# Identity products in TensorE's waits between the modulation chunks of layer 0, and the last modulation row copied ahead of a weight split

**Profile.** The page is one execution under the profiler, slowest core; times in us unless marked ns, Lnnn a source line. Parts: engine busy times, 40 slices in busy tenths (PEclk is TensorE's granted clock), DMA queues, the critical chain, the costliest instruction groups (busy, mean ns, idle before and its releaser), DMA issues.

```text
span 2103.5 us, 36156 instructions
## 1 busy us (share of the span) xinstructions
PE 2028.7 (96%) x13906; PEld 1791.6 (85%) x13906; DVE 1360.9 (65%) x2114; ACT 1019.0 (48%) x2014; POOL 162.6 (8%) x174
## 2 busy tenths in 40 slices
PE   6999998999999999999998999999999999999998
PEld 5899666888788888879966999999998999888997
DVE  5699687435556555577976667776666555786555
ACT  5475575314432232267556454445833544675443
POOL 0000000000010000100000002223030111000110
PEclk9999999999999999999999999999999999999999
DMA  7322364222222222223245545554312455444553
GB/s 285 121 83 99 120 241 181 93 88 100 80 100 88 92 100 100 100 89 143 91 164 226 180 154 180 181 191 181 111 41 81 160 185 194 180 161 142 190 187 120
DMA packets 40895, 294.54 MB, mean 140 GB/s; under 512 B 4544, under 2 KB 4544, under 8 KB 5456
## 3 DMA queue, kind: packets, MB, share of 16 engines
q1 hardware_dynamic: 40464, 290.73, 38.1%
q0 software_dynamic: 320, 2.26, 0.3%
HBM read 291.93 MB, written 1.05 MB: 139 GB/s over the span
## 4 chain that ended last, share of the span: by engine, by line
PE 87%; DVE 5%; ACT 4%; issue 1%; DMA 1%; SPq 0%; DVEq 0%; ACTq 0%
PE psum L650 21%; PE psum L648 21%; PE psum L649 21%; PE psum L1012 3%; PE psum L1016 3%; PE psum L1013 3%; PE psum L1219 2%; PE psum L886 2%; DVE weights_lo L1956 2%; PE psum L688 1%; PE psum L789 1%; PE psum L689 1%; PE psum L690 1%; PE psum L908 1%; ACT weights_hi L1358 1%
## 5 line engine op out<-in xcount | busy, mean ns | idle before, releaser
L1956 DVE TENSOR_TENSOR weights_lo<-raw_weights,weights_hi 128x2048 fp32r<-128x2048 f32 x225 | 512.6, 2290 | 175.4 <-ACT weights_hi L1358 175.0
L1358 ACT ACTIVATE weights_hi<-raw_weights 128x2048 fp32r<-128x2048 f32 x225 | 429.1, 1910 | 166.0 <-DMA raw_weights<-in_weights 144.8
L2035 DVE SCALAR_TENSOR_TENSOR xT<-psum,mods,xT 128x256 f32<-128x256 f32 x408 | 181.1, 479 | 201.2 <-PE psum L650 197.8
L650 PE MATMUL psum<-h_lo,weights_hi 128*128 128x512 f32 (+1 forms) x832 | 280.0, 337 | 0.0
L649 PE MATMUL psum<-h_hi,weights_lo 128*128 128x512 f32 (+1 forms) x832 | 279.1, 336 | 0.0
L648 PE MATMUL psum<-h_hi,weights_hi 128*128 128x512 f32 (+1 forms) x832 | 278.6, 335 | 0.1
L2830 POOL TENSOR_TENSOR ffsq<-ff 128x256 f32<-128x256 f32 (+1 forms) x128 | 116.3, 910 | 1607.8 <-ACT ff L1445 1124.5
L648 PE MATMUL psum<-weights_hi,h_hi 128*128 128x256 f32 x704 | 197.6, 281 | 0.0
L650 PE MATMUL psum<-weights_hi,h_lo 128*128 128x256 f32 x704 | 195.7, 278 | 0.0
L649 PE MATMUL psum<-weights_lo,h_hi 128*128 128x256 f32 x704 | 195.7, 278 | 0.0
L648 PE MATMUL psum<-g_hi,weights_hi 128*128 128x256 f32 x688 | 193.7, 282 | 0.0
(11 more groups left out here) (423 smaller groups left out, 4279.7 us busy)
## 6 DMA issues: line engine op xcount, KB each, us to landing
raw_weights<-in_weights SPq DMA_DIRECT2D x273, 1024.0 KB, 4.8
staged_x<-in_x_rows SPq DMA_DIRECT2D x1, 2048.0 KB, 9.4
masks<-in_masks POOLq DMA_DIRECT2D x1, 1152.0 KB, 6.8
ln_rows<-in_ln_rows POOLq DMA_DIRECT2D x1, 1024.0 KB, 7.1
out<-outrow SPq DMA_DIRECT2D x4, 256.0 KB, 2.1
rows<-in_rows SPq DMA_DIRECT2D x1, 584.0 KB, 9.8
consts<-in_consts SPq DMA_DIRECT2D x1, 388.0 KB, 3.4
cols<-in_cols SPq DMA_DIRECT2D x1, 306.0 KB, 2.8
```

The costliest lines, as they stand in the source:

```text
L650: last = mm(out, *pair(wh, vl), start=False, stop=i == len(terms) - 1)
L1358: f(w_hi[:, s, :], raw[:, s, :], ACT.Copy).then_inc(hi_done, 1)
L1956: tt_(w_lo[:, s, :], raw[:, s, :], w_hi[:, s, :].bitcast(F32), ALU.subtract).then_inc(lo_done, 1)
L2035: last = stt(xT[:, m, c], b[:, c], mods[:, l, which + m, v:v + 1], xT[:, m, c], ALU.mult, ALU.add)
```

**Old kernel.**

| what | value |
|---|---|
| median of three runs | 2101.63 us (2101.56 to 2103.09) |
| the profiled execution's own time | 2106.15 us |
| span in the profile | 2103.5 us |
| TensorE busy | 2028.7 us, 96% |
| VectorE busy | 1360.9 us, 65% |
| ScalarE busy | 1019.0 us, 48% |
| TensorE in the chain that ended last | 87% of the span |
| TensorE busy from 30 to 40 us | 5.17 us, mean granted clock 0.69 |
| TensorE busy from 40 to 50 us | 10.00 us, mean granted clock 0.79 |

**Task.**

```python
silu_c, silu_cc = silu(c), silu(c_ctx)
for i in range(2):
    mx = (silu_c @ w_ada[i] + b_ada[i])[:, None, :]    # 6 x 1024 columns
    mc = silu_cc @ w_ada[i] + b_ada[i]
    sx1, ax1, gx1, sx2, ax2, gx2 = jnp.split(mx, 6, axis=-1)
    sc1, ac1, gc1, sc2, ac2, gc2 = jnp.split(mc, 6, axis=-1)
    hc = modulate(rmsnorm(h_ctx, norm1_g[i]), sc1, ac1)  # h * (1 + scale) + shift
    hx = modulate(rmsnorm(x, norm1_g[i]), sx1, ax1)
    px = hx @ w_in[i]                                   # the first large product
    ...                                                 # attention, convolution, gates, MLP
...                                                     # the second block
```

**Change tried.**

`keep_warm(n, bank)` is a helper that the kernel has already: it issues n products of the identity with itself into a PSUM bank whose contents are no longer wanted. The change calls it at five more places around the last two modulation chunks: 3 products ahead of chunk 6, 6 ahead of the row-to-column step of row 6, 3 ahead of chunk 7, 4 behind chunk 7 and 4 behind the last row-to-column step. On VectorE, `save_row` of the last row moves from behind the low part of the first large product's weights (`next_lo`) to ahead of it.

```diff
                     for s in range(ADA_FIRST - 1):
+                        if s == ADA_FIRST - 2:
+                            keep_warm(3, 0)
                         modulation(d_bank()[:, 0:CC])
                         if s >= 1:
                             spread_row(s - 1)
...
+                    keep_warm(6, 0)
                     spread_row(ADA_FIRST - 2)
                     t.up("chunk")
+                    keep_warm(3, 0)
                     modulation(d_bank()[:, 0:CC], ada_last)
+                    keep_warm(4, 0)
                     spread_row(ADA_FIRST - 1)
+                    keep_warm(4, 0)
                     t.up("chunk", -2)
...
                     t.up("chunk", ADA_FIRST - 3)
+                    save_row(ADA_FIRST - 1)
                     next_lo()
-                    save_row(ADA_FIRST - 1)
                     set_pair(3)
```

**After the run.** The kernel needs nearly the same time, 0.16% less.

The changed kernel takes 2099.55 us (median of 14), the kernel before 2101.84 us in the same comparison (median of 14). The ratio is 0.9984, 95% interval 0.9976 to 0.9992: 0.16% faster, which is 3.4 us (1.7 to 5.0 us). This ratio is not that of the two medians, which lie 2.29 us apart, inside the interval as well. Single executions scatter more than that: 2100.08 to 2106.53 us before, 2092.77 to 2105.17 us after. So what one pair of traces says about the end has to be split into what the change did and what varied by itself.

A forecast was written before the change was run, and what follows sets the result against it. The prediction took modulation chunk transfers, then VectorE, to bound the stretch, with TensorE's clock at 0.50. Moved copy 0.6 us plus held clock 1.9 us gave 2.5 us (0.12%), for 2099.2 us, range 2097.2 to 2101.9.

The forecast's parts named there:

- What bounds the stretch: Before the first large product: modulation chunk transfers (last lands at 34.85 us), then VectorE's low part, copy and row-to-column step.
- nothing uses up a sooner start before 220 us: After the first large product starts: TensorE is busy without a break to 220 us, so the gained start carries through.
- the held clock halves the 4.40 us at the start of the first large product: First large product, 39.74 to 44.14 us: identity products keep the clock at 1.00, saving 1.9 to 2.2 us.
- the 11 that I counted: Start of the first large product: its first 11 products take 4.40 us at clock 0.50.
- the copy of the last row, moved ahead of the low part, brings 0.6 us: VectorE before the first large product: with the copy moved, that product starts near 39.1 instead of 39.74 us.
- The cost of one identity product: TensorE's waits: about 0.19 us each, so groups of 3, 4 and 6 take 0.6, 0.8 and 1.2 us.
- The strongest way to the other side: Last row-to-column step: clock falls anyway, 8 identity products push the first large product to about 40.6 us, for 2102.5 us.
- my worst case: Identity products in TensorE's waits if the clock falls all the same: up to 0.33 us each.
- the 0.9 us I had put down: Delay of the first large product if the clock falls: from 39.74 to about 40.6 us.
- The forecast of 2099.2 us: Whole kernel time, range 2097.2 to 2101.9 us; chance 0.85 within 0.2%, 0.12 faster, 0.03 slower.
- my 2.5: Whole kernel: summed gain of 0.6 us from the copy and 1.9 us from the held clock, 0.12%.

**Why the prediction was right, and where a step was off.**

The main cause of the measured outcome is the held clock: products of the identity with itself, put into TensorE's waits just ahead of the first large product, keep its granted clock at 1.00. Without them the clock falls to 0.50 (1.2 GHz) at 32.6 to 33.9 us, while TensorE mostly waits for modulation chunks and copied rows (in the first trace busy for 2.22 of the 5.00 us from 29 to 34 us), and stays there 10.24 us, into the first large product. With the 20 products in these waits there was no low clock between 25 and 60 us in either of two profiled executions of the change; with the 20 products and the copy in its old place there was one of 3.41 us, over before the large product began. The first large product took 11.08 and 11.07 us with the change instead of 13.11 and 12.60, and the last modulation 1.07 instead of 1.93 us. The 20 products alone, with the copy left in its old place, took 2098.74 us against 2103.6 (ratio 0.9979, interval 0.9969 to 0.9989); the moved copy alone took 2102.43 us (0.9998, 0.9989 to 1.0008).

Point by point:

- What bounds the stretch was right: the transfer of the last modulation chunk, then VectorE's chain (the low part of the large product's weights, the last row's copy), with the clock at 0.50 under it. It was also right that nothing uses up a sooner start before 220 us: in both traces of the change TensorE is busy without a break from 50 to 220 us.
- The forecast that the held clock halves the 4.40 us at the start of the first large product and gives 1.9 to 2.2 us had the right mechanism: 13.11 - 11.08 = 2.03 us in the first pair of traces, but 12.60 - 11.07 = 1.53 us in a second, below the range. There the low stretch began 1.3 us sooner and covered only the first 3.27 us of the product. The 4.40 us also hold 10 products, not the 11 that I counted; the sum does not depend on it.
- The forecast that the copy of the last row, moved ahead of the low part, brings 0.6 us was the step that was off: I gave it as certain, but it holds only when the row is there as VectorE comes to it. In the second trace of the change it was. From VectorE's work ahead of copy and low part to the start of the first large product it took 4.16 us, against 4.76 us in both traces of the kernel before: 0.60 us, as forecast. In the first trace of the change the chunk came late, VectorE waited 1.05 us for its row, and the low part behind it waited along: 5.30 us. With the copy moved alone the clock was low, the last modulation took 1.94 us, VectorE waited 0.69 us, and it took 4.94 us. Counted from the last chunk, the large product then started after 4.96 us, against 4.89 and 4.41 us before. So the moved copy gained 0.6 us in one trace and, by this count, lost 0.1 to 0.5 us in the three where VectorE waited. In the times none of it shows: 0.998 for the change and 0.9979 for the 20 products without the moved copy, with intervals that reach 2 to 3 us to either side.
- The cost of one identity product was mis-sized: I took 0.19 us from the weight loads, but each product is recorded twice and takes about 0.25 us (6 in 1.58 us). With the change the groups still did not hold up the first large product, which came 0.59 and 0.88 us after TensorE had run out of work in the two traces, so the sum did not change.
- The strongest way to the other side, a clock that falls all the same while the products lengthen the chain, was tried with the copy moved and only the 8 products behind the last chunk. The clock was low for 13.65 us, four products took 2.08 us, which is 0.52 us each and not the 0.33 us of my worst case, and the large product started at 6.15 us after the chunk instead of 4.89, more delay than the 0.9 us I had put down. The end of the product stood at 18.07 us against 18.00, and no rise of the time shows: 0.9997 (0.9987 to 1.0007). A later start under a low clock leaves more of the product to the time when the clock is back.
- The forecast of 2099.2 us met 2099.55 us. That it came so close is partly luck: the same kernel's executions lie between 2092.77 and 2105.17 us, and the 0.6 us of the copy were seen in one of the two traces of the change. The gain measured was 3.4 us (1.7 to 5.0), in a second comparison 4.2 us (0.998, interval 0.9966 to 0.9993), against my 2.5; by the medians of the first comparison alone it is 2.3 us. The traces show 1.56 to 2.83 us up to the end of the first large product (15.45 against 17.01, 15.17 against 18.00). Whether the other microsecond or so is real stays open; the intervals reach down to 1.7 and 1.5 us.

In the first pair of traces the gain cannot be seen at 53 us at all (52.79 against 52.85 us), as the last chunk came 2.77 us later in the changed one: the transfers had moved 293 instead of 379 GB/s from 20 to 24 us, before any added instruction. The spans then differ by 2.6 us only because of what lies behind. That the 2.6 us look like the forecast is chance; the medians and the distance from the chunk to the product's end are what counts.

It takes both groups of products. With the copy moved and only the 12 products ahead of the last chunk the kernel took 2103.97 us against 2103.6 (1.0004, 0.9995 to 1.0013): in its trace a first low stretch of 6.83 us began at 28.6 us, ahead of any added product, and was over before the last chunk. Then the last modulation ran at full clock, but TensorE stood 1.88 us before the large product, the clock fell at 42.3 us, and the product took 12.39 us. The Trainium skill, page "TensorE: Matmul & The Clock Gate", section "What's actually happening", says that "the default state is throttled, and activity releases the throttle". The traces agree: before the change TensorE was busy for 2.22 of the 5 us from 29 to 34 us, and the clock fell at 33.9 us; it came back while the large product ran without a pause; in the first trace of the change, with the waits filled, TensorE was busy for 3.85 of the same 5 us, and the clock stayed at 1.00.

**What to carry to other kernels.**

Where TensorE meets a series of short waits just ahead of dense work, look at the granted clock in the dense work, not only at the waits: here one stretch at 0.50 cost the first large product 1.5 to 2.0 us, and products with no use of their own, in waits that were there anyway, took that back. Here they had to fill the waits on both sides of the last dependency; either part of them alone brought no gain that shows. A reordering on another engine is to be sized with the time at which the source comes: a copy moved ahead of a long operation saved 0.6 us where its source was there, and where it was not (1.05 us of waiting for a late chunk, 0.69 us for a modulation at the low clock) it held the long operation up instead.

**What was not expected.**

- The start of the last modulation chunk scattered from 34.04 to 38.73 us over eight traces, with transfers that no variant touches ahead of it. That is more than the effect under study, so positions in a single pair of traces had to be counted from that chunk.
- The span behind the first large product varied from 2043.8 to 2050.7 us. About half of that spread goes with the low clock in it: taking half of the low time off leaves 2023.6 to 2027.2 us in all eight (2050.7 - 49.0/2 = 2026.2 in the longest; 2043.8 - 38.8/2 = 2024.4 in the shortest).
- The clock fell without one long pause of TensorE. In the first trace of the kernel before, the longest wait ahead of the fall at 33.9 us was 1.80 us. Before the fall at 32.6 us in the second trace of the kernel before, TensorE had been idle since 31.77 us (an instruction of 0.61 us that started at 31.16); the wait as a whole was 1.32 us by its row in the timeline.
